# Masks added to the attention biases by accumulating transfers instead of by GpSimd

### Which function is being tuned?

```python
def chunk_attention(q, k, v, rel_bias):        # first block, 6 heads, in each of 2 layers
    ...
    bias = rel_bias.astype(jnp.float32)[:, rel]
    ...
    scores = scores + bias[None, :, None, :, :]
    scores = jnp.where(valid[None, None, :, None, :], scores, NEG_INF)
    p = jax.nn.softmax(scores, axis=-1)

def neighbourhood_attention(q, k, v, rpb):     # second block, 8 heads, in each of 2 layers
    ...
    bias = rpb[:, dr[:, None, :, None], dc[None, :, None, :]]
    ...
    scores = scores + bias[None].astype(jnp.float32)
    scores = jnp.where(col_ok[None, None, None, :, None, :], scores, NEG)
```

### What was edited?

For chunk attention, GpSimd no longer adds the mask tile: it issues a transfer of the mask from DRAM that adds to the bias tile in SBUF as it is written, waits until it has landed, and then signals. The neighbourhood biases get their mask in the same way, before they are stored. The loads of these two masks into `mask` are gone (the loads of the other two stay), and the counts that VectorE waits for are renumbered.

```diff
--- before.py
+++ after.py
@@ -370,6 +370,7 @@
         s_o = sem("s_o")
         s_biasl = [sem("s_biasl0"), sem("s_biasl1")]
         s_bias = sem("s_bias")
+        s_masked = sem("s_masked")
         s_biasused = sem("s_biasused")
         s_mask = sem("s_mask")
         s_maskused = sem("s_maskused")
@@ -2846,7 +2847,7 @@
                 lo_halves()
                 dve.wait_ge(s_fev, n["fev"])
 
-            mask_index = {"sb": (2, 4), "sw": (6, 8)}
+            mask_index = {"sb": (1, 2), "sw": (3, 4)}
 
             def rotate(c0, heads, regroup):
 
@@ -3228,8 +3229,6 @@
 
             def biases(load, heads, masked=True, beside=None):
 
-                g.wait_ge(s_mask, 16 * n["mask"])
-
                 def start(h):
                     if n["bl"] >= 2:
                         g.wait_ge(s_biasused, n["bl"] - 1)
@@ -3246,9 +3245,10 @@
                     n["landed%d" % (k % 2)] += 32 if masked else 16
                     g.wait_ge(s_biasl[k % 2], n["landed%d" % (k % 2)])
                     if masked:
-                        nc.gpsimd.tensor_tensor(causal(bias, k % 2), causal(bias, k % 2),
-                                                mask[:, :, :].rearrange("p t k -> p (t k)")[:, 0:CAUSAL_W], ALU.add) \
-                          .then_inc(s_bias, 1)
+                        g.dma_start(causal(bias, k % 2), a["c_causal"][0], accum_op=ALU.add).then_inc(s_masked, 16)
+                        n["masked"] += 16
+                        g.wait_ge(s_masked, n["masked"])
+                        g.sem_inc(s_bias, 1)
                     else:
                         g.sem_inc(s_bias, 1)
                     n["bias"] += 1
@@ -3296,7 +3296,10 @@
                 slot = h % 2
                 g.wait_ge(s_nbld[slot], 64 * (n["nb_n%d" % slot] + 1))
                 n["nb_n%d" % slot] += 1
-                link(nc.gpsimd.tensor_tensor(bias[:, slot, :, :], bias[:, slot, :, :], mask[:, :, :], ALU.add))
+                g.dma_start(bias[:, slot, :, :], a["c_masks"][0].rearrange("(t p) k -> p t k", p=P), accum_op=ALU.add) \
+                 .then_inc(s_masked, 16)
+                n["masked"] += 16
+                g.wait_ge(s_masked, n["masked"])
                 g.dma_start(na_bias[h].rearrange("(t p) k -> p t k", p=P), bias[:, slot, :, :]) \
                  .then_inc(s_nbst[slot], 16)
 
@@ -3333,7 +3336,6 @@
             g.wait_ge(s_early[1], 16)
 
             for i in range(N_LAYERS):
-                load_mask(0)
                 g.dma_start(pool_w[:, :, :], a["pool_w"][i].rearrange("g c d -> c g d")).then_inc(s_pw, 16)
 
                 def chunk_bias(h, slot):
@@ -3366,8 +3368,6 @@
                     g.dma_start(lam4[:, k, :], row_bcast(a["diff_lambda_%s_2" % name][l])).then_inc(s_lam, 16)
                 g.dma_start(sink[:, :], row_bcast(a["sw_sink_2"][l])).then_inc(s_lam, 16)
 
-                load_mask(2)
-                g.wait_ge(s_mask, 16 * n["mask"])
                 for h in range(NA_HEADS):
                     slot = h % 2
                     if h >= 2:
```

### What did one profiled run look like?

One profiled execution on the slowest core, in us unless ns is written; L12 is line 12 of the kernel. 1 busy time (PEld: TensorE's weight loads), 2 busy tenths in 40 slices (PEclk: granted clock), 3 DMA queues, 4 the chain that ended last, 5 costly groups with the idle time before them and its releaser, 6 DMA issues.

```text
span 2510.7 us, 32416 instructions
## 1 busy us (share of the span) xinstructions
PE 2470.7 (98%) x11829; PEld 2031.9 (81%) x11829; DVE 1768.0 (70%) x1750; ACT 1400.9 (56%) x1524; POOL 248.4 (10%) x317
## 2 busy tenths in 40 slices
PE   9999999999999999999999999999999999999998
PEld 7778877888888888888788888778888888888887
DVE  5754557899999999989755666775465566778544
ACT  5543445677777777777544455544444455554533
POOL 3000021000000000000240111000013110300000
PEclk9999999999999999999999999999999999999999
DMA  7455443999999999999675444355548644335551
GB/s 276 153 216 181 170 138 126 374 377 366 373 368 366 372 361 377 369 369 351 224 251 204 160 161 167 127 205 214 187 166 255 219 147 177 150 144 202 201 184 67
DMA packets 89577, 595.83 MB, mean 237 GB/s; under 512 B 11616, under 2 KB 11760, under 8 KB 22016
## 3 DMA queue, kind: packets, MB, share of 16 engines
q1 hardware_dynamic: 77760, 558.99, 59.6%
q0 software_dynamic: 11712, 35.43, 5.1%
HBM read 588.09 MB, written 6.29 MB: 237 GB/s over the span
## 4 chain that ended last, share of the span: by engine, by line
PE 85%; DVE 8%; ACT 3%; issue 2%; DMA 2%; POOL 0%; DVEq 0%; SPq 0%; POOLq 0%; ACTq 0%; PEldq 0%
PE pp L676 12%; PE pp L678 12%; PE pp L677 12%; PE pp L899 6%; PE pp L903 6%; PE pp L895 6%; PE acc L678 4%; PE acc L676 4%; PE acc L677 4%; PE acc L981 3%; PE acc L987 3%; PE acc L975 3%; DVE lo_a L2889 2%; PE tp L941 2%; PE tp L688 1%
## 5 line engine op out<-in xcount | busy, mean ns | idle before, releaser
L2354 DVE TENSOR_TENSOR lo_a<-raw_a,hi_a 128x2048 fp32r<-128x2048 f32 x282 | 647.3, 2296 | 122.0 <-ACT hi_a L1715 121.2
L676 PE MATMUL pp<-hi_a,uT_hi 128*128 128x512 f32 (+1 forms) x1444 | 577.8, 400 | 4.9 <-DVE rows L2367 1.5
L678 PE MATMUL pp<-hi_a,uT_lo 128*128 128x512 f32 (+1 forms) x1444 | 562.9, 390 | 0.0
L677 PE MATMUL pp<-lo_a,uT_hi 128*128 128x512 f32 (+1 forms) x1444 | 561.4, 389 | 0.0
L1715 ACT ACTIVATE hi_a<-raw_a 128x2048 fp32r<-128x2048 f32 x282 | 538.3, 1910 | 16.4 <-DMA raw_a<-in_moe_gu 14.7
L676 PEld LDWEIGHTS pp<-hi_a,uT_hi 128*128 128x128 f32 x1444 | 272.7, 189 | 61.2 <-DVE lo_a L2261 5.0
L678 PEld LDWEIGHTS pp<-hi_a,uT_lo 128*128 128x128 f32 x1444 | 272.1, 188 | 57.9
L677 PEld LDWEIGHTS pp<-lo_a,uT_hi 128*128 128x128 f32 x1444 | 273.1, 189 | 50.9
L1736 ACT ACTIVATE hi_b<-raw_b 128x2048 fp32r<-128x2048 f32 x115 | 220.4, 1916 | 36.9 <-PE acc L987 36.6
L2393 DVE TENSOR_TENSOR lo_c<-raw_b,hi_b 128x2048 fp32r<-128x2048 f32 x87 | 199.3, 2291 | 8.7 <-ACT hi_b L1736 7.9
L1654 ACT ACTIVATE hi_a<-raw_a 128x2048 fp32r<-128x2048 f32 (+1 forms) x104 | 190.7, 1875 | 21.5 <-PE pp L678 13.8
(11 more groups left out here) (318 smaller groups left out, 3583.5 us busy)
## 6 DMA issues: line engine op xcount, KB each, us to landing
raw_a<-in_moe_gu SPq DMA_DIRECT2D x176, 1024.0 KB, 7.0
raw_b<-in_moe_wd SPq DMA_DIRECT2D x88, 1024.0 KB, 7.2
raw_a<-in_ffn_w_gu SPq DMA_DIRECT2D x88, 1024.0 KB, 6.7
raw_a<-in_w_in SPq DMA_DIRECT2D x70, 1024.0 KB, 6.8
raw_b<-in_ffn_w_down SPq DMA_DIRECT2D x44, 1024.0 KB, 5.0
raw_a<-in_ffn_gu SPq DMA_DIRECT2D x22, 1024.0 KB, 6.7
raw_a<-in_w_out SPq DMA_DIRECT2D x16, 1024.0 KB, 5.9
raw_a<-in_w_branch SPq DMA_DIRECT2D x12, 1024.0 KB, 6.0
```

The lines of the kernel that those rows point to most:

```text
L676: nc.tensor.matmul(out_ap, l_hi, r_hi, start=start, stop=False, skip_group_check=True)
L677: nc.tensor.matmul(out_ap, l_hi, r_lo, start=False, stop=False, skip_group_check=True)
L678: return nc.tensor.matmul(out_ap, l_lo, r_hi, start=False, stop=stop, skip_group_check=True)
L2354: ins = nc.vector.tensor_tensor(lo_a[:, slot, cs], raw_a[:, slot, cs], hi_a[:, slot, cs].bitcast(F32), ALU.subtract)
```

### What were the times without the change?

| | before |
|---|---|
| time, median of 3 runs | 2515.61 us (2514.51 to 2515.93) |
| span of the profiled execution, first to last instruction | 2510.7 us |
| TensorE matmul busy | 2470.7 us (98%) |
| VectorE busy | 1768.0 us (70%) |
| ScalarE busy | 1400.9 us (56%) |
| GpSimd busy | 248.4 us (10%), 317 instructions |
| DMA queue of GpSimd | 11712 packets, 35.43 MB, 5.1% of 16 engines' span |
| all DMA | 595.83 MB, mean 237 GB/s |
| mean granted TensorE clock | 0.997 |
| chain that ended last, by engine | PE 85%, DVE 8%, ACT 3%, issue 2%, DMA 2%, POOL 0% |

### What did the forecast say?

TensorE was taken to bound the kernel nearly everywhere. The sum was 2515.6 + 7 (chunk attention, two layers at 3.5 us) - 0.6 (VectorE's gain) = 2522 us, range 2514.5 to 2533.

### Faster or slower?

Change in run time: +0.85%.

The changed kernel takes 2534.54 us, the median of 4 runs (2533.4 to 2539.17); beside it on the same chip the kernel before takes 2515.06 us (2512.12 to 2515.93). The ratio is 1.0085, 95% interval 1.0074 to 1.0097: slower by 0.85%, some 19.5 us between the medians, where 6.4 us were forecast. The time lies outside the forecast range. The profiled execution took 2533.4 us, its span is 2531.6 us, 20.9 us longer than before, and the mean granted clock is nearly the same (0.996 against 0.997).

What follows compares the result with a forecast made beforehand.

Steps and rivals of the forecast that it cites:

- The neighbourhood biases are off the path: Neighbourhood bias preparation, two layers: 16 additions become transfers, about 40 us a layer, taken by GpSimd's wait of up to 177 us.
- A bias would be ready about 9 us after the previous use, so that the fourth head's comes 3.4 us late and the last two 4 to 6: Chunk attention: the accumulating transfer lands at about 53 behind queued loads, while VectorE takes the bias at 49.48.
- TensorE would absorb 2 to 3 us, leaving 3.5 us a layer: Chunk attention's late heads: TensorE's own work absorbs an estimated 2 to 3 us; 3.5 us a layer, 7 us together.
- The start of chunk attention would hardly move: Second layer's first bias: the 4.75 us mask wait goes, and a first accumulation of an estimated 5 us replaces it.
- The load wait that goes is a gain: Second layer's chunk attention start: GpSimd's loads no longer wait 4.75 us for the mask; VectorE had waited 6.80 us.
- VectorE gains under 1 us from a quieter GpSimd: VectorE beside GpSimd: a gain put under 1 us, entered in the sum as 0.6 us off.

### Why was the prediction wrong?

The main cause of the slowdown: in chunk attention an addition that GpSimd had ready 3 to 5 us after the previous bias was used became a transfer that has to be issued, wait its turn in GpSimd's own queue and land, which takes 3.6 to 19.5 us. VectorE stood still for what came late, and TensorE behind it: of the 20.9 us between the two profiled executions TensorE stood still for 16.6, and its matmuls took 4.3 us longer at the lower clock. The chunk part alone made the kernel 0.91% slower (interval 0.76 to 1.07), as much as the whole change (0.85%); the neighbourhood part alone changed nothing (ratio 1.0001). With the same twelve transfers issued one head earlier into a third buffer, and the constants out of their way, the kernel was only 0.23% slower than before (0.13 to 0.33).

Point by point:

- **The neighbourhood biases are off the path.** Right, and the size too: about 40 us a layer were estimated, and GpSimd's wait behind the preparation shrank by 43 and 50 us with nothing lost. But the margin was misread. The forecast set 177 us against it; that wait lies elsewhere, and the one behind the preparation was 79 us long, of which 36 and 29 are left.
- **A bias would be ready about 9 us after the previous use, so that the fourth head's comes 3.4 us late and the last two 4 to 6.** Right in mechanism, and near in size. The fourth, fifth and sixth heads' scores waited 4.70, 4.89 and 2.82 us. With the transfer issued ahead of the next head's loads the fourth waited 0.54 us, and a layer's six heads took 2 us less: standing behind those loads was part of it.
- **TensorE would absorb 2 to 3 us, leaving 3.5 us a layer.** The term was mis-sized. The six heads took 5.3 us longer in layer one and 5.4 us in layer two. Behind layer one 1.4 us of the delay were regained, behind layer two nothing: the kernel ended 0.2 us further behind than its last late scores.
- **The start of chunk attention would hardly move: an estimated 5 us for the first accumulation in place of a wait that goes.** This is the step that failed. It was worked out for layer two, and even there the start lengthened by 1.2 us (by 1.4 to 3.9 us in the other kernels tried). In layer one VectorE had not waited for GpSimd before, and the first transfer took 19.5 us, because GpSimd issues 1.8 MB of constants between the first bias loads and it. The first scores came 10.2 us late. With the constants at the same time on another queue, that transfer took 9.7 us; with them behind all heads, 7.9 us. So its place in the queue cost about 10 us (8 in another trace of the same opening) and the weight stream beside it most of the rest. The forecast never looked at what else stood in that queue in layer one. Of the 10.2 us, 4.4 are another term that the forecast lacked: TensorE's product for these scores was itself that much later. It had waited 2.77 us behind weights that landed later, and its clock then fell to 0.70 for 5 us. The bias was late by the other 5.8.
- **The load wait that goes is a gain.** It was none. The kernel before with that wait moved behind the loads took 2516.37 us against 2514.25 us, and its first scores came 1.9 us later: GpSimd's loads and constants then run beside the opening's weight loads, and ScalarE gets its second tile of weights later.
- **VectorE gains under 1 us from a quieter GpSimd.** Right in size: where GpSimd's addition had run beside it, a pair of weight splits took 4.48 us and not 5.30, once a layer. The kernel before with that addition moved away gained nothing that can be measured (2515.6 against 2516.37 us, intervals overlapping).

The forecast sum was +6.4 us: 7 for the two layers' later heads, nothing for the starts, and 0.6 taken off for VectorE. Measured between the two profiled executions: 10.7 for the later heads, 11.4 for the two starts, 1.4 regained and 0.2 elsewhere, 20.9 us. The range reached to 2533 us, 1.5 us short of the median.

Adding in the transfer is itself a lesser part. With plain transfers of the same size into another tile the kernel was still 0.55% slower (0.38 to 0.72); each accumulating one took 0.4 us more to issue and up to 3 us more to land.

What stays open: moving the constants behind the heads brought the first scores from 38.3 to 30.3 us, and the total stayed at 1.009. The trace shows where it went: 0.9 us in the six heads, 5.5 us behind them (2.3 us of TensorE's wait for the pool matrices, and an estimated 3.4 us of lower clock), and 2.8 us in a longer start of layer two, where the first bias's loads and its mask landed later. Why they land later there, in kernels that do the same at that place, was not tried, nor was any kernel that keeps the clock up while the transfers stay late.

### What carries over to other kernels?

Before an operation on an engine becomes a transfer, list everything that the issuing engine has put in its queue ahead of it, at every place where the transfer is issued, and the first one above all: a transfer's time is its place in the queue plus its landing beside the other streams, and neither shows in the instruction that it replaces. A round trip between one use and the next costs its full length less the slack there; off the path it is free (sixteen transfers of 6 to 10 us at no cost), and on it one buffer more was worth more (a cost of 0.22 to 0.23% is left of 0.85%) than a shorter transfer (0.55% left with a plain one). When a delay is taken away at one place, look whether the same stall comes back at the next: here it moved from the first head to the second, the third, or the stage behind. And a stage in which TensorE stands still is paid twice if its clock falls after it: 4.3 of the 20.9 us here.

### What did the runs show of the hardware that was not expected?

- An accumulating transfer of 128x384 float32 from DRAM into SBUF takes GpSimd 0.88 to 0.97 us to issue, where a plain one takes 0.54, and lands in 3.6 to 3.9 us with nothing ahead of it, where the plain one takes 2.7 to 3.0. For 128x512 the issue takes 1.28 us. The Trainium skill (DMA: Bandwidth & Descriptors, section SWDGE vs HWDGE vs iDMA) says that only GpSimd's path can accumulate and that one queue is allocated to it; no run here tried another path for it, but 17.7 to 19.5 us behind the constants and 9.7 us beside them, on another queue, fit that.
- Six issues on ScalarE's queue during the opening held ScalarE for 6 us, the last alone for 3.27 us, where the first took 0.45.
- TensorE's granted clock fell in the changed kernel after TensorE had stood still: to 0.70 from 25 to 30 us after 2.23 busy us of 5, and to 0.50, the lower level, from 40 to 45 us after 0.37 of 5. The kernel before has 1.00 there.
- Starting loads sooner can make the work later: with GpSimd's loads 6 us earlier in the opening, the first scores came 1.9 us later, and ScalarE's wait for the weights of the opening had grown from 0.37 to 1.96 us.
